# Attention outputs turned by transposing DMAs instead of TensorE products with the identity

## The edit

The "turn" steps leave the list. The sync queue issues one transposing DMA from `ons[t]` straight into `oT` for every head and half, placed between the stores (first block) or loads (second block) of keys and values. VectorE waits for the transfer of the head before it writes `ons[t]` again, and TensorE and ScalarE wait for that of head 15 at the start of branch B.

```diff
--- before.py
+++ after.py
@@ -88,7 +88,7 @@
             yield "keys", h, kt
             yield "values", h, kt
 
-    behind, turns, hold, k = deque(), deque(), 0, 0
+    behind, hold, k = deque(), 0, 0
     yield from inputs(0)
     for h in range(16):
         ahead = deque(inputs(h + 1) if h < 15 else ())
@@ -109,23 +109,13 @@
                             s = behind.popleft()
                             yield ("attend", *s)
                             if s[2] == s[3] - 1:
-                                turns.append([6, s[0], s[1]])
                                 hold = 2
-                for x in turns:
-                    x[0] -= 1
-                while turns and turns[0][0] <= 0:
-                    yield ("turn", *turns.popleft()[1:])
                 done += 1
                 while ahead and len(ahead) > (steps - 2 - done) * total / steps:
                     yield ahead.popleft()
         yield from ahead
     while behind:
-        s = behind.popleft()
-        yield ("attend", *s)
-        if s[2] == s[3] - 1:
-            turns.append([6, s[0], s[1]])
-    while turns:
-        yield ("turn", *turns.popleft()[1:])
+        yield ("attend", *behind.popleft())
 
 
 GROUP0 = {"a": 64, "b": 128, "up": 192, "attention": 400}
@@ -307,6 +297,7 @@
     x1_in, out_st = ([dsig("%s%d" % (n, b)) for b in range(3)] for n in ("x1_loaded", "out_stored"))
     out_acc = [dsig("out_added%d" % oq) for oq in range(4)]
     w_in = [dsig("weights%d_loaded" % i) for i in range(3)]
+    turned = [dsig("head_turned%d" % t) for t in range(2)]
     keys_out, values_out, keys_in, values_in = (
         [dsig("%s%d" % (n, b)) for b in range(2)] for n in ("keys_stored", "values_stored", "keys_loaded", "values_loaded"))
 
@@ -580,7 +571,7 @@
                         if o == 0 and which == "a":
                             e.wait_ge(*dve_u.at("gated", blk, 15, t))
                         if o == 0 and which == "b":
-                            e.wait_ge(*dve_t.at("turn", blk, 15, t))
+                            e.wait_ge(*turned[t].at(blk, 15))
                         for g in range(16):
                             src = A4[:, 4 * t:4 * t + 4, g, :] if which == "a" else oT[:, g, t * 512:(t + 1) * 512]
                             ins = e.matmul(py, lhsT=wv[:, g, oc * 128:(oc + 1) * 128], rhs=src, start=(g == 0), stop=(g == 15))
@@ -734,14 +725,6 @@
                         group.mark("attended", blk, h, t)
                         banks[0].free = dve_t.at("rows", blk, h, t, 0)
                         banks[1].free = dve_t.at("rows", blk, h, t, 1)
-                else:
-                    bank = ring.take()
-                    out = psum["turn_o", blk, h, t] = open_bank(bank).bitcast(BF16)[:, 0:512]
-                    e.wait_ge(*dve_t.at("rows", blk, h, t, 1))
-                    for s in range(4):
-                        ins = e.transpose(out=out[:, s * 128:(s + 1) * 128], in_=ons[t][:, s, :], identity=ident[:, :])
-                    ins.then_inc(*group.inc("turn_o", blk, h, t))
-                    bank.free = dve_t.at("turn", blk, h, t)
             ring.over(4, 4)
 
         def out_stage(blk):
@@ -977,6 +960,8 @@
                         e.wait_ge(*dve_b.at("gated", which, blk, o - 1, t) if which == "a" else dve_b.at("merged", blk, o - 1, t))
                     elif which == "a":
                         e.wait_ge(*act_m.at("square", blk, 3, NTT - 1))
+                    else:
+                        e.wait_ge(*turned[t].at(blk, 15))
                     e.wait_ge(*group.at(which, blk, o, t, "g"))
                     e.activation(out=tmpf[t], in_=psum[which, blk, o, t, "g"], func=AF.Sigmoid).then_inc(*act_b.inc(which, blk, o, t))
 
@@ -1433,7 +1418,7 @@
                 elif what == "attend" and step[3] == step[4] - 1:
                     e.wait_ge(*group.at("attended", blk, h, t))
                     if h >= 1:
-                        e.wait_ge(*group.at("turn_o", blk, h - 1, t))
+                        e.wait_ge(*turned[t].at(blk, h - 1))
                     for b in range(2):
                         o3 = banks[b].ap.rearrange("p (s c) -> p s c", s=2)
                         rs = stat[:, 48 + 2 * b:50 + 2 * b]
@@ -1443,9 +1428,6 @@
                         e.wait_ge(*dve_t.at("recip", blk, h, t, b))
                         e.tensor_tensor(out=ons[t][:, 2 * b:2 * b + 2, :], in0=o3[:, :, 0:128], in1=rs.unsqueeze(2).broadcast_to([128, 2, 128]),
                                         op=ALU.mult).then_inc(*dve_t.inc("rows", blk, h, t, b))
-                elif what == "turn":
-                    e.wait_ge(*group.at("turn_o", blk, h, t))
-                    e.tensor_copy(out=oT[:, h, tsl], in_=psum["turn_o", blk, h, t]).then_inc(*dve_t.inc("turn", blk, h, t))
 
         def out_stage(blk):
             e.wait_ge(*gg1_in.at(blk))
@@ -1706,7 +1688,14 @@
             if blk == 1:
                 e.wait_ge(*dve_u.at("gated", 1, 15, 1))
             e.dma_start(out=posi, in_=pos_d[:, blk * NT:(blk + 1) * NT].partition_broadcast(128)).then_inc(*pos_in.inc(blk))
+            def turn_head(h, t):
+                e.wait_ge(*dve_t.at("rows", blk, h, t, 1))
+                e.dma_start_transpose(out=oT[:, h, t * 512:(t + 1) * 512].rearrange("p (s q) -> p s q", s=4), in_=ons[t]).then_inc(
+                    *turned[t].inc(blk, h))
+
             for h in range(16):
+                if blk == 0 and h >= 1:
+                    turn_head(h - 1, 0)
                 keys, values = KV[h % 2][0][:, 0:NT], KV[h % 2][1][:, 0:8, :]
                 kept = values_d[h].rearrange("p (k d) -> p k d", k=8)
                 if blk == 0:
@@ -1717,6 +1706,8 @@
                     e.dma_start(out=keys_d[h], in_=keys).then_inc(*keys_out[h % 2].inc(h))
                     e.wait_ge(*act_t.at("values", 0, h, 1))
                     e.dma_start(out=kept, in_=values).then_inc(*values_out[h % 2].inc(h))
+                    if h >= 1:
+                        turn_head(h - 1, 1)
                 else:
                     e.wait_ge(*keys_out[h % 2].at(h))
                     e.wait_ge(*values_out[h % 2].at(h))
@@ -1728,9 +1719,17 @@
                         e.wait_ge(*values_in[h % 2].at(h - 2))
                     e.dma_start(out=keys, in_=keys_d[h]).then_inc(*keys_in[h % 2].inc(h))
                     e.dma_start(out=values, in_=kept).then_inc(*values_in[h % 2].inc(h))
+                    if h >= 2:
+                        turn_head(h - 2, 1)
+                    if h >= 1:
+                        turn_head(h - 1, 0)
+            if blk == 1:
+                turn_head(14, 1)
             e.wait_ge(*group.at("nope", blk, 15, 1))
             e.wait_ge(*gg_out.at(0))
             e.dma_start(out=gg1b, in_=gg_d[0:1, :].partition_broadcast(128)).then_inc(*gg1_in.inc(blk))
+            turn_head(15, 0)
+            turn_head(15, 1)
             e.wait_ge(*group.at("attended", blk, 15, 1))
             for n in range(4):
                 if n == 3:
```

## The program it belongs to

```python
def attend(args):
    qb, i = args                                               # qb: (B, Q_BLOCK, H, Dqk)
    s = jnp.einsum('bqhd,bkhd->bhqk', qb, k).astype(jnp.float32) * scale
    ...
    p = jax.nn.softmax(s, axis=-1).astype(v.dtype)
    return jnp.einsum('bhqk,bkhd->bqhd', p, v)                 # (B, Q_BLOCK, H, V_HEAD)

o = lax.map(attend, (q_blocks, jnp.arange(n_blocks)))         # (NB, B, Q_BLOCK, H, V_HEAD)
...
y_b = mla_attention(q_lat, kv_lat, k_pe, positions, q_norm_g, w_uq, kv_norm_g, w_ukv) @ w_branch_b
merged = jax.nn.sigmoid(g_a) * y_a + jax.nn.sigmoid(g_b) * y_b
x = x + gate1 * rmsnorm(merged @ w_out, post_norm1_g)
```

## Baseline

| | |
|---|---|
| time, median of 3 runs | 4325.8 us (4320.92 to 4652.25) |
| profiled execution, time | 4323.86 us |
| profiled execution, span of the slowest core | 4322.3 us |
| PE busy | 4164.7 us (96%) |
| DVE busy | 1791.6 us (41%) |
| ACT busy | 1440.6 us (33%) |
| turning products, L742 | 256, 219 ns median of one |
| copies of turned tiles, L1448 | 64, 425 ns median of one |

### Profiler output for the unedited kernel

One profiled execution on the slowest core, in us unless ns is written; L12 is line 12 of the kernel. 1 busy time (PEld: TensorE's weight loads), 2 busy tenths in 40 slices (PEclk: granted clock), 3 DMA queues, 4 the chain that ended last, 5 costly groups with the idle time before them and its releaser, 6 DMA issues.

```text
span 4322.3 us, 62280 instructions; the slowest of 8 cores (4299.5 to 4322.3 us)
## 1 busy us (share of the span) xinstructions
PE 4164.7 (96%) x22586; PEld 2024.6 (47%) x22586; DVE 1791.6 (41%) x3469; ACT 1440.6 (33%) x2594; POOL 127.2 (3%) x210
## 2 busy tenths in 40 slices
PE   3999998899999999999999999999999999999999
PEld 2444445554444444444444444666444444444444
DVE  1644447743266765520014104343122655555103
ACT  4233334420154444410043102766201544444101
POOL 0000000000000000000020000000000000000000
PEclk9889998999999999999999999999999999999999
DMA  9937843577566563334594332112334633333356
GB/s 208 161 69 137 171 85 84 98 156 117 105 159 105 103 115 74 73 72 86 119 159 80 76 78 53 39 39 75 88 78 95 168 80 78 78 78 66 75 104 175
DMA packets 56808, 438.49 MB, mean 101 GB/s; under 512 B 5792, under 2 KB 5824, under 8 KB 30016
## 3 DMA queue, kind: packets, MB, share of 16 engines
q0 software_dynamic: 31248, 334.51, 42.8%
q1 hardware_dynamic: 25264, 100.00, 7.0%
HBM read 714.40 MB, written 46.19 MB: 176 GB/s over the span
## 4 chain that ended last, share of the span: by engine, by line
PE 88%; DMA 6%; DVE 4%; issue 1%; ACT 1%; DVEq 0%; POOL 0%; SPq 0%; ACTq 0%; POOLq 0%
PE ps L805 24%; PE ps L824 14%; PE ps L575 10%; PE ps L586 10%; PE ps L553 5%; PE ps L755 4%; PE ps L729 3%; DMA sb_wslot<-w_up 3%; PE ps L712 3%; PE ps L713 3%; PE ps L514 3%; PE ps L478 2%; DMA sb_wslot<-w_uv 2%; PE ps L608 2%; PE ps L663 1%
## 5 line engine op out<-in xcount | busy, mean ns | idle before, releaser
L805 PE MATMUL ps<-sb_mrg,sb_wslot 128*128 128x512 bf16 x5632 | 1222.7, 380 | 5.4 <-DMA sb_wslot<-w_up 5.4
L805 PEld LDWEIGHTS ps<-sb_mrg,sb_wslot 128*128 128x128 bf16 x5632 | 552.0, 98 | 672.2 <-issue 13.1
L586 PE MATMUL ps<-sb_big,sb_wslot 128*128 128x512 bf16 x2048 | 462.9, 379 | 0.0
L575 PE MATMUL ps<-sb_big,sb_wslot 128*128 128x512 bf16 x2048 | 462.9, 379 | 0.0
L824 PE MATMUL ps<-sb_wslot,sb_big 128*128 128x512 bf16 x2048 | 460.8, 379 | 0.0
L586 PEld LDWEIGHTS ps<-sb_big,sb_wslot 128*128 128x128 bf16 x2048 | 200.4, 98 | 241.6
L824 PEld LDWEIGHTS ps<-sb_wslot,sb_big 128*128 128x128 bf16 x2048 | 200.4, 98 | 241.6
L575 PEld LDWEIGHTS ps<-sb_big,sb_wslot 128*128 128x128 bf16 x2048 | 200.0, 98 | 237.4
L981 ACT ACTIVATE sb_scr<-ps 128x512 f32<-128x512 f32 x128 | 76.4, 597 | 686.8 <-PE ps L575 686.6
L1522 DVE SCALAR_TENSOR_TENSOR sb_xtr<-sb_xtr,sb_cols 128x512 f32<-128x512 f32 x240 | 180.4, 752 | 267.3 <-ACT sb_xtr L1088 259.7
L1087 ACT ACTIVATE sb_xtr<-ps 128x512 f32<-128x512 f32 x240 | 143.4, 598 | 427.3 <-PE ps L805 423.4
(11 more groups left out here) (270 smaller groups left out, 4586.1 us busy)
## 6 DMA issues: line engine op xcount, KB each, us to landing
sb_wslot<-w_up POOLq DMA_DIRECT2D x44, 2048.0 KB, 13.2
sb_wslot<-w_ada POOLq DMA_DIRECT2D x24, 2048.0 KB, 23.5
sb_wslot<-w_down POOLq DMA_DIRECT2D x28, 1408.0 KB, 9.5
sb_wslot<-w_uv POOLq DMA_DIRECT2D x16, 2048.0 KB, 17.8
sb_wslot<-w_ag POOLq DMA_DIRECT2D x16, 2048.0 KB, 13.4
sb_wslot<-w_bg POOLq DMA_DIRECT2D x16, 2048.0 KB, 14.7
sb_scr<-x SPq DMA_DIRECT2D x23, 1024.0 KB, 11.6
sb_wslot<-w_out POOLq DMA_DIRECT2D x8, 2048.0 KB, 15.9
```

Source lines behind the costliest of these rows:

```text
L575: ins = e.matmul(pg, lhsT=wv[:, kc, 256 + oc * 128:256 + (oc + 1) * 128], rhs=h[:, :, kc, :], start=(kc == 0), stop=(kc == KC - 1))
L586: ins = e.matmul(py, lhsT=wv[:, g, oc * 128:(oc + 1) * 128], rhs=src, start=(g == 0), stop=(g == 15))
L805: ins = e.matmul(out, lhsT=wv[:, kc, c0:c0 + 128], rhs=mrg[:, kc, t * 512:(t + 1) * 512], start=(kc == 0), stop=(kc == KC - 1))
```

## Expected

The prediction took TensorE to bound both attention stages and summed 4325.8 - 14 (TensorE) - 2 (VectorE) + 7 (losses at the block edge and in key stores) to about 4318 us, with a range of 4303 to 4385 us.

## On the chip

New time over old: 1.0114, so slower.

| | before | after |
|---|---|---|
| time, median | 4399.19 us of 4 runs | 4374.09 us of 4 runs |
| ratio after / before, 95% interval | | 1.0114 [1.0085, 1.0144] |
| time of the profiled execution | 4323.86 us | 4373.78 us |
| spans of the 8 cores | 4299.5 to 4322.3 us | 4317.8 to 4372.2 us |

In some runs one die was slowed: both medians of this table contain such runs, while every ratio, and every time further down, is of the others. The kernel became slower by 1.1%, about 50 us. The middle of the eight spans rose by less, from 4310.7 to 4340.5 us (each the mean of the fourth and fifth): the time is that of the slowest core, and the cores lie further apart than before.

The account below looks back on a forecast made before the run.

Parts of the forecast that it names:

- TensorE is relieved by about 14 us, VectorE's part brings 1 to 2 us: Both attention stages: 64 groups at 0.22 us save about 14 us in TensorE's chain, dropped VectorE copies 1 to 2 us.
- At 3 to 10 us a transfer nothing waits inside the stages: Both attention stages: 128 KB transfers taking 3 to 10 us finish within a head of 14.8 or 29.6 us, without waits.
- Each buffer has about one head, 14.8 us in block 0, until it is written again: Attention stages: a buffer is rewritten about one head later, 14.8 us in the first block, 29.6 us in the second.
- The nearest price is that of a store of 256 KB: Sync queue: lacking any transposing DMA row, it took 256 KB stores as nearest, 2.9 and 9.7 us to landing.
- Up to 3 us are lost by key stores that queue behind transfers: Sync queue: key stores waiting behind the added transfers cost up to 3 us.
- 2 to 5 us are lost at the edge to branch B: End of first block's attention: last transposition starts near 895.8 us, first use 10.4 us later, 2 to 5 us lost.
- The sum is about 4318 us: Whole kernel: 4325.8 - 14 - 2 + 7, given as about 4318 us.
- The way to the other side: First block: transposing DMA takes 10 us alone, heads grow 5 us, about 4398 us; over 2% slower had chance 0.15.

## Afterwards

### Why the prediction was wrong

The prediction was 4318 us, with a range up to 4385 us that held the measured 4374 us, and it called the change slightly faster; it is slower by 1.14% [0.85, 1.44].

The main cause of the measured outcome: in the attention of block 0 the transposing DMAs share the DMA engines with 2 MB loads of weights. A transposing DMA landed in 2.4 us when alone and in 3.6 us in the median. When it met such a load (a meeting) the longest landing was 14 to 27 us, and up to 63.8 us at the end of the block, where two loads were in flight. VectorE may not write the buffer again until then, and TensorE stands behind VectorE: the attention of block 0 took 300 us and not 237 on the slowest core. With six of these loads cut to 256 KB and the transposing DMAs kept as they are, the kernel took 4312.1 us, 0.19% less than before the change; with the transposing DMAs in block 1 alone, where VectorE waits for none of them, 4315.8 us.

Point by point:

- **TensorE is relieved by about 14 us, VectorE's part brings 1 to 2 us.** Right as far as it can be seen. The attention of block 1, which has half of the products, became 9.1 to 9.7 us shorter over the cores, a little more than half of the 16 us.
- **At 3 to 10 us a transfer nothing waits inside the stages.** This is the step that failed. Its range came from medians, 2.9 and 9.7 us for stores of 256 KB. A median over seven or eight transfers hides how they spread. In the kernel before, on its slowest core, the key and value stores that met the first 2 MB modulation load took 10.8 and 11.9 us, at the second 16.2 and 16.6 us, at the third 18.7 and 22.2 us, and at the fourth 19.8 and 32.6 us. It is such transfers that decide: one late transfer in a head stops the engine, however fast the others are. A plain copy of the same 128 KB in place of the transposing DMA lands in 2.4 us in the median, but in 11 to 24 us when it meets such a load, and costs 0.34% [0.19, 0.48].
- **Each buffer has about one head, 14.8 us in block 0, until it is written again.** Right as a length, and too short. At the first such meeting, on the slowest core, the transfer was issued at 688.98 us, VectorE had nothing else left to do from 701.65 us, and it landed 19.32 us after its issue: 12.7 us of cover, then 6.8 us of wait.
- **The nearest price is that of a store of 256 KB.** The forecast compared kilobytes, and not packets, nor what stands ahead in the queue. A transposing DMA is 544 packets (the packets under 512 bytes rose from 5792 to 40608, and 34816 / 64 = 544), the plain copy 144 by the same count (those under 2 KB rose from 5824 to 15040). In the 26 us around the first meeting the weights' queue started 288 packets, for a load of 2 MB and one of 640 KB. From 694 to 704 us, beside these loads, the engines started 129 packets of the weights' queue and 128 of the sync queue: one for one. So a transfer with more packets than the loads is not through before they are. The Trainium skill has this turn-taking as a rule, in "DMA: Bandwidth & Descriptors", section "Queues, rings and completion order": each engine goes round between the queues that have work, a whole packet at a time. The trace agrees, by the 129 against 128 packets. What the extra packets cost is small where it can be seen by itself. In the first meeting VectorE waited 3.8 to 6.9 us with transposing DMAs, 3.8 to 6.7 us with plain copies in pieces of 256 bytes, and 1.5 to 4.3 us with plain copies in pieces of 1 KB. The kernel with pieces of 256 bytes came to a ratio of 1.0083 and the one with pieces of 1 KB to 1.0034, but most of that gap is not the pieces' doing: four issues in place of one let a second transfer run into two of the loads.
- **Up to 3 us are lost by key stores that queue behind transfers.** It was the other way round: in three of the four meetings the transposing DMAs stood behind the stores, which take 16 to 33 us there even without the change. How much of the delay is the stores' and how much the transposing DMAs' own was not separated.
- **2 to 5 us are lost at the edge to branch B.** The edge cost 6.5 us in ScalarE and 1.0 us in TensorE on the slowest core, 9.6 and 4.9 us on one other, and nothing on the remaining six. It isn't where the time went; the heads before the edge are.
- **The sum is about 4318 us.** Its terms, 4325.8 - 14 - 2 + 7, give 4316.8 us; the difference is of no weight here.
- **The way to the other side: the transposing DMA is slow by itself, at 10 us, and each head of block 0 grows by 5 us.** The place was right, and the mechanism wrong. By itself it takes 2.4 us, against 1.9 us for the plain copy, and only four to six waits stand out, each in a meeting with a load or right behind one. That the measured 4374 us lies inside the stated range, whose upper end was drawn towards this rival, is luck. The Trainium skill, in "Advanced Engine Details and Errata", section "X-Bar Transpose (TRN2)", calls transposing DMAs as fast as regular ones; this trace has 2.4 us against 1.9 us for a lone transfer, and 16.3 to 19.4 us against 14.0 to 16.8 us for the first one that meets a load, so here they are slower.
- **Not foreseen: the slowest core sets the time.** Four of eight cores had a landing over 30 us at the end of block 0. The middle span rose by 30 us, the slowest by 50 us. With the modulation loads of the first three meetings made small, the time was still 4346.4 us, and on two cores VectorE waited 56 and 68 us in all at the end of block 0, against 18 to 29 us on the others. With the loads for branch B made small instead, no landing was over 24 us, and the kernel took 4329.5 and 4331.4 us.

What stays open: why the DMA engines fall to a low rate for some 40 us at the end of block 0 on some cores (25 GB/s on the slowest core, 28 GB/s on that of the kernel with small modulation loads) while they are recorded as busy. In one profile of each kernel it was seen with transposing DMAs and two 2 MB loads in flight, and not with one load less, nor with plain copies of 1 KB or 256-byte pieces. That the transposing is needed for it is suggested by that, not shown. Most of what the slowest core lost beyond the plain copy's loss is in this stretch.

### What to carry to other kernels

Before work moves from an engine to a DMA queue, lay the transfers beside the loads that are in flight at that moment and beside what stands ahead of them on their own queue. Price them by the landing in a meeting with a load, not by the median: here 14 to 27 us against 2.4 us. The kernel before had already shown such landings, in its single stores of 16 to 33 us. Count packets and not only bytes, and give the buffer behind such a transfer cover for the longest load that can come in between. In block 1 the transfers also met 2 MB loads, but were issued 6 us or more into them and landed within 11 us, and the same change gave 9.1 to 9.7 us in the stage.

### What the runs showed of the hardware

A transfer of 128 KB between places of SBUF took 2.4 us transposing and 1.9 us plain when alone; the issue of the transposing one took 1.19 us on the sync queue, and 0.47 us that of the plain one. While a queue was held up, an issue took up to 10.2 us on the slowest core. During a 2 MB load the engines started one packet of the sync queue for each packet of the weights' queue (128 against 129 in 10 us). Stores of 256 KB that took 2.0 us alone took 16.0 to 20.4 us beside the second to fourth of these loads, in the kernel before. TensorE came out of the long idle stretch at a granted clock of 0.78 in the first 14 us of branch B, and of 0.93 from 953 to 1100 us. The 0.07 that are missing in these 147 us are worth 147 x 0.07 = 10.3 us, which is nearly the 10.7 us that the stage lost on top of the stall.
